# Delta rule in chunks of 128, run between the later input units

## The diff under test

- The input units come in another order (keys, queries, values of the delta rule first, then the cross attention, the gated MLP and the delta rule's gate). Each step of the delta rule is set behind or within one unit's products, from unit 8 to unit 35, on TensorE, VectorE and ScalarE alike.
- The delta rule takes two chunks of 128 tokens in place of four of 64.
- Its inverse starts from blocks of 16 rows: these are stored to DRAM and loaded again with one block to each group of 16 partitions, solved row by row on VectorE, and carried back in the same way. Two levels of doubling bring them to 64, and one more product step to 128.
- GpSimd no longer takes part in the delta rule; it only lowers weights.
- x is loaded again, since its memory holds delta rule data meanwhile. Five own blocks are loaded between the last input units.

The core of the diff:

```diff
 CHUNK = 64
-CHUNKS = S // CHUNK
-LEVELS = 6
+BLK = 16
+LEVELS = 2
...
+V_CQ, V_CZ, V_U, V_V, V_Z, V_DZ = 24, 28, 32, 36, 40, 44
+FIRST_LOADS = V_Z
...
-            stream(ap["w_in"], 28, U_IN)
+            for n in range(FIRST_LOADS):
+                load(ap["w_in"], U_IN, n // RING, n % RING)
             sp.wait_ge(sg("xa_product"), XA_OUT)
+            sp.dma_start(X[:], ap["x"]).then_inc(ends_io, 16)
...
-            stream(ap["w_in"], IN_UNITS, U_IN, 28 // RING)
-            for n in range(RING + 2):
-                load(ap["w_out"], U_OUT, n // RING, n % RING)
...
+                elif slot in EARLY_SLOTS:
+                    sp.wait_ge(sg("scan_made"), M_OUT1)
+                elif slot == 7:
+                    sp.wait_ge(sg("gmlp_made"), GMLP_GATED)
                 elif slot < OWN_R:
-                    sp.wait_ge(pe_half, 2 * U_OUT + 2)
+                    sp.wait_ge(lin_lo2, 2 * L_MIXED + 2)
...
+            m = 0
+            for n in range(FIRST_LOADS, IN_UNITS):
+                load(ap["w_in"], U_IN, n // RING, n % RING)
+                if n == FIRST_LOADS + 3:
+                    sp.wait_ge(conv_used, 24)
+                    sp.wait_ge(sg("scan_made"), M_OUT1)
+                    sp.dma_start(own_block[:], ap["own_block"]).then_inc(tab_ld, 16)
+                    sp.dma_start(after[:], ap["after"]).then_inc(tab_ld, 16)
+                    sp.dma_start(same_token[:], ap["same_token"]).then_inc(tab_ld, 16)
+                    sp.dma_start(before[:], ap["before"]).then_inc(tab_ld, 16)
+                if n >= FIRST_LOADS + 3 and n % 2 == 1 and m < OWN_EARLY:
+                    load_own(m)
+                    m += 1
+            for n in range(RING + 2):
+                load(ap["w_out"], U_OUT, n // RING, n % RING)
+            for m in range(OWN_EARLY, OWN_R):
+                load_own(m)
             for n in range(RING + 2, OUT_UNITS):
                 load(ap["w_out"], U_OUT, n // RING, n % RING)
-                first = n - RING - 2
-                for m in range(OWN_WITH[first], OWN_WITH[first + 1]):
-                    load_own(m)
-            for n in range(OWN_WITH[-1], OWN_UNITS):
+                load_own(OWN_R + n - RING - 2)
...
+            def load_blocks():
+                act.wait_ge(sg("at_out"), 16)
+                for b in range(P // BLK):
+                    act.dma_start(blk[b * 16:(b + 1) * 16, :, :],
+                                  at_dram[b * BLK:(b + 1) * BLK, :].rearrange("j (n i) -> n j i", i=P)[:, :, b * BLK:(b + 1) * BLK]).then_inc(sg("blk_in"), 16)
...
+            def load_solved():
+                act.wait_ge(sg("tri_out"), 2 * 16)
+                act.wait_ge(sg("tri_zero"), 2)
+                for n, full in enumerate((pt, qt)):
+                    for b in range(P // BLK):
+                        act.dma_start(full[b * BLK:(b + 1) * BLK, :, b * BLK:(b + 1) * BLK],
+                                      tri_dram[n, b * 16:(b + 1) * 16, :].rearrange("n (i j) -> i n j", j=BLK)).then_inc(sg("tri_in"), 16)
...
+            beside = {2: (decay_terms,), 4: (exp_sums, store_rows), 5: (load_rows,), 8: (lambda: head_squares(0), exp_rows),
+                      10: (lambda: head_norms(0),), 11: (exp_differences,), 13: (store_products,), 14: (load_blocks,),
+                      16: (lambda: head_squares(1),), 18: (lambda: head_norms(1),), 19: (store_solved,), 20: (load_solved,), 21: (decayed_keys,),
+                      23: (lambda: level_copies(0),), 25: (lambda: level_copies(1),), 27: (last_copy,), 28: (first_values,),
+                      30: (lambda: xa_exponentials(0),), 31: (lambda: scan_out(0),), 32: (lambda: xa_exponentials(1),), 33: (lambda: scan_norm(0),),
+                      34: (lambda: scan_out(1),), 35: (lambda: scan_norm(1),), 41: (centred_squares,), 43: (layer_std,)}
...
+            for v in range(IN_UNITS - 1):
+                conv_half(0, 0, U_IN + v + 2, 0)
+                if v <= V_CQ:
+                    evict(v)
+                for work in beside.get(v, ()):
                     work()
-                if n < 23:
-                    conv_half(0, U_IN + 28, n + 2, 1)
-            for g in range(4):
-                act.wait_ge(sg("inv_p0"), g + 1)
-                act.activation(pt[:, 4 * g:4 * g + 4, :].rearrange("p a n -> p (a n)"), turned_ps[g], ACT.Copy
-                               ).then_inc(sg("inv_upd"), 1)
-            act.wait_ge(sg("qk_out"), 2)
-            for lev in range(1, LEVELS):
-                for g in range(4):
-                    act.wait_ge(sg("inv_x"), lev * 4 + (g - 3))
-                    act.activation(xt[:, 4 * g:4 * g + 4, :].rearrange("p a n -> p (a n)"), ps[:, g, :], ACT.Copy
-                                   ).then_inc(sg("inv_xc"), 1)
-                if lev == 1:
-                    act.wait_ge(evac[1], U_OUT // 2)
-                    act.activation(qkv[:, 23, :], ycv[:, 1, :], ACT.Silu).then_inc(conv_used, 1)
-            act.wait_ge(sg("k_t"), 1)
-            for n in (*range(8, 16), *range(8)):
-                if n == 0:
-                    act.wait_ge(sg("kbg"), 2)
-                h, t = n // 2, n % 2
-                act.activation(kd[:, n, :], psf[:, n * P:(n + 1) * P], ACT.Copy, scale=ecol[:, t, 1, h:h + 1]).then_inc(sg("kd"), 1)
-            act.wait_ge(sg("v_dt"), 1)
-            for n in range(8):
-                h, t = n // 2, n % 2
-                act.activation(vb[:, n, :], pair_ps[0][:, n * P:(n + 1) * P], ACT.Copy, scale=gbt[:, t, 1, h:h + 1]).then_inc(sg("vb"), 1)
-            conv_unit(0, U_OUT, 1)
+                if v > V_CQ:
+                    evict(v)
+                conv_half(0, 0, U_IN + v + 2, 1)
...
+            def solve_rows(first, end):
+                for i in range(first, end):
+                    part = tmp[:, 0:i, 0:i]
+                    step(dve.tensor_tensor(part, tri[:, 0:i, 0:i].rearrange("p j c -> p c j"), blk[:, 0:i, i].unsqueeze(1).broadcast_to([P, i, i]), ALU.mult))
+                    step(dve.tensor_reduce(tri[:, i, 0:i], part, AX, ALU.add))
...
+            beside = {0: (memory_values,), 1: (narrow_columns,), 2: (decay_columns,), 3: (decay_sums,), 8: (lambda: decay_difference(0),),
+                      9: (lambda: decay_difference(1),), 10: (lambda: scale_heads(0), decayed_beta), 11: (decayed_rows,), 12: (key_products,),
+                      13: (clear_solved,), 14: (causal_decay,), 15: (lambda: level_masks(0),),
+                      16: (solve_start, lambda: solve_rows(1, 8)), 17: (lambda: solve_rows(8, BLK), solve_turn), 18: (lambda: scale_heads(1),),
+                      19: (query_products, decayed_queries), 22: (lambda: level_masks(1),), 23: (lambda: level_updates(0, range(4)),),
+                      25: (lambda: level_updates(1, range(4)),), 27: (last_update,), 28: (last_values,),
+                      29: (lambda: scan_copy(vn[0], ps_d, S_VN0), lambda: xa_maxima(0)), 30: (lambda: scan_copy(st1, ps_c, S_S1), lambda: xa_normed(0)),
+                      31: (scan_corrected, lambda: xa_maxima(1)), 32: (lambda: scan_copy(vn[1], ps_c, S_VN1), lambda: xa_normed(1)),
+                      33: (lambda: scan_scaled(0), lambda: xa_turned(0)), 34: (lambda: xa_turned(1),), 35: (lambda: scan_scaled(1), xa_gated),
+                      39: (layer_sum,), 40: (layer_centred,), 41: (layer_squares,), 43: (layer_norm_out,), 44: (values_by_token,), 45: (spatial_gating,)}
...
-            for lev in range(1, LEVELS - 1):
-                level(lev)
...
+            def by_chunk(bank, n, lhsT, rhs, halves=2):
+                for half in range(halves):
+                    rows_ = slice(half * CHUNK, (half + 1) * CHUNK)
+                    z = mm(bank[rows_, (n % 4) * P + half * CHUNK:(n % 4) * P + (half + 1) * CHUNK], lhsT[rows_, n, rows_], rhs[rows_, n, rows_])
+                return z
...
+            def scan_first():
+                pe.wait_ge(sg("inv_upd"), 4 * LEVELS + 1)
+                pe.wait_ge(sg("vb_early"), 8)
+                pe.wait_ge(sg("vb_late"), TT)
+                for h in range(8):
+                    z = mm(ps_d[:, h * P:(h + 1) * P], qt[:, 2 * h, :], vb[:, 2 * h, :])
+                z.then_inc(sg("scan_mm"), 1)
...
+            def scan_state():
+                pe.wait_ge(sg("scan_made"), M_VN0)
+                for h in range(8):
+                    z = mm(ps_c[:, h * P:(h + 1) * P], kd[:, h, :], vn[0][:, h, :])
+                z.then_inc(sg("scan_mm"), 1)
...
+            middle = {2: narrow_columns, 24: lambda: level_squares(0, (3,)), 25: lambda: level_products(1), 26: lambda: level_squares(1, (3,)),
+                      27: last_products, 28: lambda: values_by_token(1)}
+            at_end = {0: (memory_values,), 3: (decay_sums,), 9: (lambda: head_sums(0),), 12: (key_products,), 17: (lambda: head_sums(1),),
+                      19: (query_products,), 20: (keys_by_token,), 22: (lambda: level_products(0),), 23: (lambda: level_squares(0, (0, 1, 2)),),
```

(144 more changed lines are left out.)

852 lines of the change are left out of this document (328 added, 524 removed).

## The computation

```python
def gated_delta_rule(q, k, v, g, beta):
    # State S_t = a_t (I - b_t k_t k_t^T) S_{t-1} + b_t k_t v_t^T, o_t = S_t^T q_t
    ...
    C = DN_CHUNK            # 64
    ...
    g_cum = jnp.cumsum(g, axis=-1)
    ...
    decay = jnp.exp(jnp.where(tri, diff, -jnp.inf))
    kb = k * beta[..., None]
    vb = v * beta[..., None]
    a = jnp.where(strict, jnp.einsum('bhnid,bhnjd->bhnij', kb, k) * decay, 0.0)
    T = lax.linalg.triangular_solve(a + eye, jnp.broadcast_to(eye, a.shape),
                                    left_side=True, lower=True, unit_diagonal=True)
    value = jnp.einsum('bhnij,bhnjd->bhnid', T, vb)
    k_cumdecay = jnp.einsum('bhnij,bhnjd->bhnid', T, kb * jnp.exp(g_cum)[..., None])
    attn_intra = jnp.where(tri, jnp.einsum('bhnid,bhnjd->bhnij', q, k) * decay, 0.0)
    ...
    def step(state, inp):
        v_new = val_c - jnp.einsum('bhid,bhde->bhie', kcd_c, state)
        o_c = jnp.einsum('bhid,bhde->bhie', qg_c, state) + jnp.einsum('bhij,bhje->bhie', ai_c, v_new)
        state = state * jnp.exp(gl_c)[..., None, None] + jnp.einsum('bhid,bhie->bhde', kd_c, v_new)
        return state, o_c

def first_block(...):
    h = rmsnorm(x, ln_g[l])
    proj = h @ w_in[l]
    ...
    mixed = jnp.concatenate([out_a, out_b, out_c], axis=-1)
    x = x + mixed @ w_out[l]
```

## Where the time went without the edit

| what | us |
|---|---|
| median of 3 runs | 1195.44 |
| the profiled execution's own time | 1192.09 |
| its span on the slowest core | 1190.3 |
| spans of the 8 cores | 1164.9 to 1190.3 |
| TensorE busy on the slowest core | 956.0 (80%) |
| GpSimd busy | 492.5 (41%) |
| VectorE busy | 418.0 (35%) |
| ScalarE busy | 338.4 (28%) |
| bytes moved | 292.64 MB, mean 246 GB/s |

### Its profile

One profiled execution on the slowest core, in us unless ns is written; L12 is line 12 of the kernel. 1 busy time (PEld: TensorE's weight loads), 2 busy tenths in 40 slices (PEclk: granted clock), 3 DMA queues, 4 the chain that ended last, 5 costly groups with the idle time before them and its releaser, 6 DMA issues.

```text
span 1190.3 us, 17118 instructions; the slowest of 8 cores (1164.9 to 1190.3 us)
## 1 busy us (share of the span) xinstructions
PE 956.0 (80%) x7459; PEld 694.5 (58%) x7459; DVE 418.0 (35%) x676; ACT 338.4 (28%) x520; POOL 492.5 (41%) x252
## 2 busy tenths in 40 slices
PE   3999999999899988977999899966656564565564
PEld 3999999999899987866786466534000121110010
DVE  6471000125456767342333621100010136444433
ACT  5443255436356624351332311100000001100001
POOL 6687667878678847343674000000000003323230
PEclk9888888999899989997999999975555666555566
DMA  9634334555473410106999999999999999999997
GB/s 302 233 115 177 138 140 154 198 177 191 147 248 142 143 37 8 66 9 221 310 342 343 330 346 345 329 345 342 333 346 346 332 333 314 336 346 335 341 341 254
DMA packets 42730, 292.64 MB, mean 246 GB/s; under 512 B 5776, under 2 KB 6560, under 8 KB 7840
## 3 DMA queue, kind: packets, MB, share of 16 engines
q1 hardware_dynamic: 32544, 221.93, 54.1%
q0 software_dynamic: 9216, 67.11, 16.4%
q10 hardware_dynamic: 896, 2.51, 0.7%
HBM read 290.86 MB, written 0.28 MB: 245 GB/s over the span
## 4 chain that ended last, share of the span: by engine, by line
PE 52%; DMA 32%; DVE 10%; POOL 2%; ACT 2%; issue 1%; SPq 0%; DVEq 0%; POOLq 0%; ACTq 0%
PE banks L1631 50%; DMA wown<-in_w_own 19%; DMA v_rows<-in_expert_v,expert 13%; POOL wlo L554 2%; PE banks L1720 2%; DVE gv L1252 1%; DVE qt L1290 1%; DVE qt L1319 1%; DVE pt L1318 1%; DMA mem_in<-in_mem 1%; DVE T L1053 1%; DVE spare L1618 1%; DVE T L1141 1%; DVE mem_lo L1060 1%; DVE ycv L1229 1%
## 5 line engine op out<-in xcount | busy, mean ns | idle before, releaser
L554 POOL TENSOR_TENSOR wlo<-raw,whi 128x1024 fp32r<-128x1024 f32 x152 | 377.4, 2503 | 157.6 <-ACT whi L663 157.5
L619 POOL DMA_INDIRECT u_rows<-in_expert_u,expert x32 | 30.1, 942 | 406.9 <-DVE expert L1593 324.1
L663 ACT ACTIVATE whi<-raw 128x1024 fp32r<-128x1024 f32 x152 | 156.7, 1054 | 120.4 <-PE banks L1631 116.2
L1631 PE MATMUL banks<-xhi,whi 128*128 128x256 f32 x1088 | 160.2, 293 | 4.9 <-DVE ycv L1229 4.2
L1631 PE MATMUL banks<-xlo,whi 128*128 128x256 f32 x1088 | 155.8, 288 | 2.7 <-POOL xlo L602 2.7
L1631 PE MATMUL banks<-xhi,wlo 128*128 128x256 f32 x1088 | 154.4, 287 | 2.0 <-POOL wlo L554 2.0
L1631 PEld LDWEIGHTS banks<-xhi,whi 128*128 128x128 f32 x1088 | 144.5, 201 | 19.3 <-issue 13.9
L1631 PEld LDWEIGHTS banks<-xlo,whi 128*128 128x128 f32 x1088 | 143.6, 200 | 2.9 <-POOL xlo L602 2.9
L1631 PEld LDWEIGHTS banks<-xhi,wlo 128*128 128x128 f32 x1088 | 142.2, 198 | 2.5 <-POOL wlo L554 2.5
L1631 PE MATMUL banks<-v_rows,gated 128*32 128x512 f32 x256 | 57.8, 992 | 74.9 <-DMA v_rows<-in_expert_v,expert 71.6
L1618 DVE SCALAR_TENSOR_TENSOR spare<-u_rows,banks 128x1024 f32<-128x1024 f32 x64 | 78.2, 1221 | 102.7 <-DMA u_rows<-in_expert_u,expert 65.2
(11 more groups left out here) (377 smaller groups left out, 1162.3 us busy)
## 6 DMA issues: line engine op xcount, KB each, us to landing
wown<-in_w_own SPq DMA_DIRECT2D x128, 1024.0 KB, 24.4
raw<-in_w_in SPq DMA_DIRECT2D x52, 1024.0 KB, 5.9
raw<-in_w_out SPq DMA_DIRECT2D x16, 1024.0 KB, 6.4
raw<-in_w_kv SPq DMA_DIRECT2D x8, 1024.0 KB, 14.0
mem_in<-in_mem SPq DMA_DIRECT2D x4, 512.0 KB, 9.6
X<-in_x SPq DMA_DIRECT2D x1, 2048.0 KB, 26.2
dec<-rows ACTq DMA_DIRECT2D x1, 1024.0 KB, 6.7
lev_a<-rows ACTq DMA_DIRECT2D x1, 1024.0 KB, 14.4
```

The costliest lines, as they stand in the source:

```text
L554: pool.tensor_tensor(wlo[:, (2 * u + h) % 4, :, :], raw[:, u % RING, h * HALF:(h + 1) * HALF, :], whi[:, (2 * u + h) % 4, :, :].bitcast(F3 ...
L619: pool.indirect_dma_start(rows[:], None, ap[table], bass.IndirectOffsetOnAxis(ap=expert[:, t:t + 1], axis=0)).then_inc(done, 16)
L663: act.activation(whi[:, (2 * j + h) % 4, :, :], raw[:, j, h * HALF:(h + 1) * HALF, :], ACT.Copy).then_inc(hi_ready, 1)
L1631: return nc.tensor.matmul(o, lhsT, rhs, start=start, stop=stop, **k)
```

## On the chip

The kernel now needs 6.7% less time.

The kernel takes 1114.74 us (median of 4 runs, 1107.73 to 1188.09) where the kernel before took 1193.18 us beside it (median of 4); by the runs without a disturbed die the ratio is 0.9329, 95% interval 0.9217 to 0.9441. The profiled execution took 1107.91 us, with a span of 1106.1 us on its slowest core, core 1.

A forecast was written before the change was run, and what follows sets the result against it. TensorE was taken as the limit ahead of the emptied stretch and the DMA engines behind it. 1195 us less 56 us in the stage and 28 us in the tail gave 1111 us, 8 in 10 between 1082 and 1145 us.

The forecast's parts named there:

- 56 us ahead of the output units: Term one, the stage before the output units: 93 us go, 22 us of work and some 15 us of stalls return.
- stretch of 93 us: From 429.2 to 522.3 us: no input or output unit in work, inverse and scan going between TensorE and VectorE.
- 22 us of TensorE's work: Between units: some 220 small and 90 full products, estimated at 8 and 11 us, plus sums.
- 15 us of stalls: Between units: VectorE's queue, small scattered transfers and the shorter handover should stall TensorE for some 15 us.
- 28 us off the tail: Term two, from 522.3 to 1190.3 us: earlier own blocks, no first-block wait and transfers starting sooner save 28 us in all.
- the transfer time of five own blocks: In the tail: five own blocks land earlier, -15 us.
- the wait of 9.1 us for the first of them: In the tail: TensorE no longer waits 9.1 us for the first own block.
- The way to the other side: About 44 units each 2.5 us late: 110 us of stalls replace 15, about 1206 us; slower by over 1%: 0.03.

The follow-up runs named there:

- the last experiment: Kernel after with the delta rule from the block solution on put in one block behind unit 29: 1164.68 us, ratio 0.9606 to the kernel before.

## Looking back

### Why the prediction was right, and where it was not

The forecast was 1111 us, as 1195 less 56 us ahead of the output units and 28 us behind them. Measured were 1114.74 us, and in the profiles a span shorter by 84.2 us. The main cause is a form of the delta rule with less work for TensorE, whose waits are filled with the products of the input units. (What follows are means of two cores with a full clock.)

- The shorter form of the delta rule (two chunks and two doubling levels from blocks of 16 rows, in place of four chunks and six levels) takes work from TensorE. Up to the start of the output units TensorE was busy 466.7 us before and 421.1 us after, and idle 44.7 and 36.4 us. So of the 54.0 us gained there 45.7 are work that is gone and 8.3 are waiting.
- Spreading the steps over the input units keeps that gain, since the shorter form has longer waits of its own. With all of it from the block solution on put back in one piece behind input unit 29, TensorE had as little work but was idle for 71.3 us. Then the output units started at 500.6 us instead of 457.1, and the core took 1146.5 us instead of 1099.4. Of the 54 us only 11 were left.

A core with a full clock gained 70 us in all: 54 ahead of the output units and 16 behind their start. What the spreading would be worth for the old, longer form was not run. In its stretch of 93 us TensorE was idle for only 10.4 us, so there was little more than that for other products to fill.

- **The stretch of 93 us goes, and its work costs 37 us between the units: right in the sum, wrong in both parts.** The output units start 54.0 us earlier on the cores with a full clock, so the stretch costs 39 us in its new place. The forecast had 22 us of TensorE's work and 15 us of stalls in it. In the stretch TensorE was busy 82.8 us and idle 10.4 us; with 45.7 and 8.3 us less in all, some 37 us of work came back by this count and only 2 us of waiting. The work was undercounted: the forecast took some 220 small products, and the trace of the kernel after has 416 (64x64) in the inverse alone, 24.3 us. That the forecast's parts nearly add up to what was measured is luck. It also told of the stretch as a going back and forth between engines, where TensorE was in fact busy for nine tenths of it.
- **The stalls that are left have one main place.** Without the row-by-row solution of the 16-row blocks the kernel is 11 us faster. There VectorE's queue is full (19.16 of 20 us busy from 240 to 260 us too, on core 4), and TensorE waits for the convolution of a unit behind it.
- **The shorter form counted with the overlap: not separated in the forecast.** What it shortens is TensorE's work. In one piece it took 90 us, since the trip of the blocks through DRAM and back and their solution left TensorE idle for about 37 us, from 265 to 302 us. The old kernel with three of its doubling levels left out gained 27 us, so cutting levels does pay where nothing takes their place.
- **28 us off the tail: the term that was mis-sized.** It measured 15.9 us. The forecast counted the transfer time of five own blocks, 15 us, and the wait of 9.1 us for the first of them as separate gains. With the early loads undone both came back, and the kernel lost only 7.9 us: TensorE again waited 9.4 us for the first own block, and that wait is what the early loads save. The blocks' own transfer time is not won besides, for the slots cap it: with the early loads the DMA engines sink to 0.49 busy at the end of the output units, waiting for TensorE to free a slot, and without them they stay at 0.91. The forecast had said that the slots are no more than before, and did not draw that from it. The other 8 us lie within the output units too. The kernel before waited a second time, 4.8 us for lowered weights and 9.6 us for an own block (core 4, 547.7 to 562.4 us), and the changed kernel does not, even without the early loads. What in the change removes this second wait was not isolated.
- **The sum came out because of a second error.** It started from the slowest core of the profile before, which was one of two that were granted 0.81 of the full clock from 60 to 200 us and started its output units at 526.8 us, where cores at 1.00 started at 505.8 to 512.4 us. In the profile after no core was held back in that stretch, so the slowest core gained some 14 us that the change did not make: 84 us there, against 70 us on the cores with equal clocks.
- **The way to the other side, 110 us of stalls because 44 steps are each 2.5 us late: did not come.** TensorE was idle for 36.4 us in all up to the output units, less than the 44.7 us of the kernel before. Most steps are read by the next engine a unit or more later, about 6 us.

By the Trainium skill (the page "SBUF — State Buffer", section "Who interferes with whom") a VectorE instruction with two SBUF inputs contends with a GpSimd instruction that reads SBUF, and one with a single input, outside its two-port modes, does not. The traces here agree. GpSimd and VectorE on core 1 of the kernel after, while GpSimd lowers weights (181.0 to 201.6 us) and just behind it (start, length, what, shape):

```profile
181.03 20.56 POOL L563 TENSOR_TENSOR wlo<-raw,whi 128x1024 fp32r<-128x1024 f32 x8 [5.13 <-ACT whi L625]
...
192.93 1.67 DVE L1266 TENSOR_TENSOR tmp<-tri,blk 128x1 f32<-128x1 f32 x1
194.63 0.16 DVE L1267 TENSOR_REDUCE tri<-tmp 128x1 f32<-128x1 f32 x1
194.82 2.12 DVE L1266 TENSOR_TENSOR tmp<-tri,blk 128x4 f32<-128x4 f32 x1
...
201.87 0.20 DVE L1266 TENSOR_TENSOR tmp<-tri,blk 128x25 f32<-128x25 f32 x1
```

The same instructions on core 4 with everything in one block, where GpSimd is idle:

```profile
279.36 0.16 DVE L1266 TENSOR_TENSOR tmp<-tri,blk 128x1 f32<-128x1 f32 x1
279.55 0.15 DVE L1267 TENSOR_REDUCE tri<-tmp 128x1 f32<-128x1 f32 x1
279.74 0.16 DVE L1266 TENSOR_TENSOR tmp<-tri,blk 128x4 f32<-128x4 f32 x1
```

A product of one element in each partition took 1.67 us instead of 0.16, while the sum with one input took 0.16 and 0.15. The seven first row pairs, four of them beside GpSimd, took 10.3 us instead of 3.0, so VectorE's queue is 7.3 us longer there. A part of the 11 us is probably this contention; how large it is was not isolated, since no run kept the solution spread and moved GpSimd away from it.

What stays open: what the old form would gain from being spread, how the 11 us divide between VectorE's own work and the contention, and what removes the second wait of the output units.

### What to carry to other kernels

- A serial chain of small steps across engines costs its length, not its work. Put one step into each unit of a stream that TensorE can run without it: here the same arithmetic cost 90 us in one piece and some 43 us less when spread.
- Before a stretch is counted as waiting, read TensorE's busy time in it. Here it was busy 83 of 93 us, which no overlap can fill; only a form with less work could take that away.
- Loading ahead is worth no more than the slots allow: before counting a block's transfer time as won, look whether the transfers later stand still for a free slot, and do not count it beside the wait that it removes.
- When profiles are compared, take cores with the same granted clock. The slowest core of one profile may be slow for a reason that the change has nothing to do with.

### What the runs showed of the hardware

- The granted clock was held at 0.81 on pairs of cores at a time: cores 2 and 3 in the profile before (60 to 200 us), cores 0 and 1 without the early loads, cores 2, 3, 6 and 7 without the row solution, while their neighbours had 0.99 to 1.00. In the profile before it moved the output start from 505.8 to 512.4 us to 525.0 and 526.8 us. The Trainium skill ("TensorE: Matmul & The Clock Gate", section "Part 1: The HAM clock gate") tells of a peak-current limiter that takes the whole die to 13/16; the level agrees with the 0.81 here, the extent does so only in part. In the profile before two cores of a die had it and two did not, while in the kernel after, run again beside the last experiment, all four cores of one die had 0.81 to 0.82.
- Four VectorE products of 128x512 with two SBUF inputs took 9.14 us in all beside GpSimd's lowering of weights in the kernel after (core 1), and 2.50 us with the second half of the delta rule in one block (core 2), where GpSimd had just run dry:

```profile
180.83 9.14 DVE L1253 TENSOR_TENSOR lev_a<-at__94,cst 128x512 f32<-128x512 f32 x4
```

```profile
281.77 2.50 DVE lev_a L1253 x4
```

A step that was planned for a gap beside a busy GpSimd took over three times its length here.
